# Prompt attention: the value products of the two older jobs ahead of this job's turns at every second job

## The chip, the cores and the metric

The kernel runs on one core of a Trainium2 chip. A core has engines that each work through a queue of their own, in order, and that hold each other back through semaphores: PE (TensorE, matrix products and transposes), DVE (VectorE), ACT (ScalarE), POOL (GpSimd) and SP (SyncE, which issues most DMAs). The metric is the device time of one execution in microseconds, as the median of several runs.

## The reference

One layer of a hybrid decoder trunk is computed for a prompt of 1024 tokens and for 8 sequences that decode one token each. From a projection of the input come, among others, the queries of 8 heads (64 wide) and, for 2 groups of 4 heads, keys and values of three attention branches. For the prompt, the part that matters here is, for each head h and each block of 128 queries:

```
selected : p = softmax(q k_sel^T * 0.125 - slope*dist, causal)           o_s = p v_sel
window   : p = softmax(q k_win^T * 0.125 - slope*dist, last 512 keys)    o_w = p v_win
compressed: p = softmax(q k_cmp^T * 0.125 - slope*dist, 63 block keys)   o_c = p v_cmp
out = g0 * o_c + g1 * o_s + g2 * o_w          (gates: sigmoid of a projection)
```

(With 16 key blocks of 64 and 16 to select, the selected branch of the prompt is plain causal attention.) Besides this stage there are the projections, the same attention for the 8 decode sequences over paged caches, a gated linear recurrence, the merge of the two branches, two layer norms and an MLP of width 4096.

## The kernel before, in words

The prompt's attention stage lies between about 219 us and 519 us of the profiled span. It is cut into 128 jobs, NJ = 16 * NQ with NQ = 8 query blocks. Job j decodes (`job(j)`) into a pair of heads (j // 32), a query block i (j // 4 % 8), a kind wc (j // 2 % 2) and which head of the pair (j % 2). Kind 0 is the selected branch with i + 1 key blocks of 128; kind 1 is the window branch with at most 5 key blocks, together with the 64 compressed keys. So two jobs that follow each other, an even one and the odd one behind it, are the two heads of the same block and kind; i runs from 0 to 7 over 32 jobs, and then the next pair of heads begins. In what follows "i small" means the jobs whose key blocks fit into one group of four: selected jobs with i up to 3, window jobs with i up to 2.

One job passes these steps:

- `scores(j)` on PE (L796 to L807): products of queries with keys into PSUM banks 0 to 3, with masks added by products with a unit matrix. It waits until the exponentials of the job that held the banks before are done.
- `maxima(j)` on DVE (L1585, L1591): row maxima of the scores in PSUM.
- `exp(j)` on ACT (L1278, L1284): exponentials with row sums, PSUM to SBUF.
- `scale(j)` on DVE (L1601 to L1607): reciprocal of the sums, probabilities times reciprocal and gate. It signals p_dve.
- `turn(j, gi)` on PE (L824): 128x128 transposes of the probabilities into PSUM bank 4 or 5, one call for each group of up to four key blocks. The first group waits for p_dve of its job, each group for the copy of the group two back, which held the same bank.
- the copy of the first group on ACT (L1306; it signals t_act) and of the second group on DVE (`second(j)`, L1619; it signals t_dve), PSUM to PT[j % 3] in SBUF.
- `pv(n)` on PE (L843), once for the two jobs 2n and 2n+1: products of the values with the turned probabilities, into PSUM bank 6 or 7. It waits for the t_act and the t_dve of job 2n+1. Every transposed block of the two jobs has one product, which the profile shows as two MATMUL records.
- `out(n)` on ACT (L1290) every fourth job: the finished 128x128 block to SBUF.

Nothing of this issues a DMA. The order on each engine is written out by hand. With four score banks, jobs of one bank have their scores four jobs ahead of their turns, jobs of two banks (larger i) two jobs ahead. In that two-bank part the queues hold, at step j:

- PE: scores(j+2), turn(j), and at even j pv(j/2 - 1), which is the pair of jobs j-2 and j-1
- DVE: maxima(j+2), scale(j+1), second(j)
- ACT: exp(j+1), copy of the first group of j, at every fourth job out

In the one-bank part it is scores(j+4), maxima(j+4), scale(j+3) and exp(j+3) instead. At j = 20, 36, 52, 68, 84 and 100 ACT stages the next 512 queries (`stage_q`, L1249, L1250) and DVE stages its share (`slope_row`, L1536, L1541) behind that job's step; at j = 2 the keys of the second group are staged in the same way.

In the profile's lines a turn can be told by its count of transposes (i + 1 for a selected job, 6 for a window job with i of 4 or more), and pv by its count of records (24 for two window jobs with i of 4 or more).

Of the kernel before, what the change touches and what calls it, by code (L numbers as in the profile page):

```python
# [142 lines left out]
def hybrid_step(nc, x_p, x_s, c_cmp, c_sel, c_win, state, table, w_in, cmp_w, cmp_pos, lb_logits, norm_g,  # L143
                w_br_a, w_br_b, w_out, ln1_g, ln1_b, w_up, w_down, ln2_g, ln2_b, consts, kpos, dbias, before_d,
                y_p, y_s_out, cmp_p, sel_p, win_p, hg_p, cmp_s, sel_s, win_s, hg_s):
    with ExitStack() as ctx:
# [19 lines left out]
        def mask(name, i=0, n=P):  # L166
            at = CONSTS[name][0] + i * n
            return masks[:, at:at + n]
# [122 lines left out]
        def job(j):  # L291

            pair, i, wc, two = j // 32, j // 4 % NQ, j // 2 % 2, j % 2
            return 2 * pair + two, i, wc

        def blocks(j):

            h, i, wc = job(j)
            if not wc:
                return [(0, P * b, P, P * b) for b in range(i + 1)]  # L300
            lo = max(0, i - 4)
            return [(1, P * b, P, P * (b - lo)) for b in range(lo, i + 1)] + [(2, 0, NCMP_P, P * (i + 1 - lo))]

        def groups(j):
            bl = blocks(j)
            return [bl[:4]] + ([bl[4:]] if len(bl) > 4 else [])
# [15 lines left out]
        def first_bank(j):  # L322

            return bank_at[j] % 4

        def held_by(j):

            return max((x for x in range(j) if bank_at[x] + 4 < bank_at[j + 1]), default=-1)

        def scored(j):  # L330

            return max(x for x in range(NJ) if held_by(x) <= j)
# [3 lines left out]
        def evacuations(gr):  # L336

            full = sum(n == P for _, _, n, _ in gr)
            return [(P, 0, P * full)] * (full > 0) + [(NCMP_P, P * full, P * (full + 1))] * (full < len(gr))

        def exps(j):

            return 6 * (j // 4) + (1, 2, 4, 6)[j % 4]
# [120 lines left out]
        def copied(i):  # L464

            mine = wsteps[i][1] in BY_ACT
            return (w_act if mine else w_dve), sum((s in BY_ACT) == mine for _, s in wsteps[:i + 1])
# [73 lines left out]
        def _(sp):  # L541
            def load_unit(n):
                v, c, m, _, _ = units[n]
                if n >= WR:
                    sp.wait_ge(*unit_done(n - WR))
                for half in range(2):
                    sp.dma_start(wring[:, n % WR, 4 * half:4 * half + 4, 0:m], v[half][:, :, c:c + m]
                                 ).then_inc(w_in_s[n % WR], 16)
# [163 lines left out]
        def _(pe):  # L712
# [54 lines left out]
            def scores(j):  # L767

                h, i, wc = job(j)
                if j % 16 == 0:  # L770
                    pe.wait_ge(q_s, 4 * (j // 16 + 1))
                    pe.wait_ge(q_row, 4 * (j // 16 + 1))
                if j % 64 == 0:
                    pe.wait_ge(ka_act, 2 * (h // 4 + 1))
                    pe.wait_ge(ka_dve, 4 * (h // 4 + 1))
                    pe.wait_ge(ka_pool, (2, 5)[h // 4])
                if j == 0:
                    pe.wait_ge(mk_act, 1)
                if j == 2:
                    pe.wait_ge(kc_act, 1)  # L780
                    pe.wait_ge(kc_dve, 2)
                    pe.wait_ge(ka_pool, 3)
                if held_by(j) >= 0:
                    pe.wait_ge(e_act, exps(held_by(j)))
                qa, qb = q1[h % 2][:, P * i:P * (i + 1)], q2[h % 2][0:65, P * i:P * (i + 1)]
                g = h // 4
                if not wc:
                    spans = [(0, g, k0, min(512, P * (i + 1) - k0), k0) for k0 in range(0, P * (i + 1), 512)]
                else:
                    lo, n = P * max(0, i - 4), P * min(i + 1, 5)  # L790
                    spans = [(1, g, lo + k0, min(512, n - k0), k0) for k0 in range(0, n, 512)]
                n = spans[-1][3] + spans[-1][4]
                adds = [(n - P, mask("causal"))] + ([(0, mask("winlow"))] if wc and i >= 4 else [])
                for br, g, k0, n, col in spans:
                    out = PS[:, first_bank(j) + col // 512, col % 512:col % 512 + n]
                    pe.matmul(out, qa, k1[:, br, g, k0:k0 + n], start=True, stop=False)  # L796
                    mine = [(c, m) for c, m in adds if col <= c < col + n]
                    mm = pe.matmul(out, qb, k2[br][g][0:65, k0:k0 + n], start=False, stop=True)  # L798
                    for c, m in mine:
                        mm = pe.matmul(PS[:, first_bank(j) + c // 512, c % 512:c % 512 + P], mask("ident"), m, start=False,  # L800
                                       stop=True, skip_group_check=True)
                if wc:
                    col = blocks(j)[-1][3]
                    cmp = PS[:, first_bank(j) + col // 512, col % 512:col % 512 + NCMP_P]
                    pe.matmul(cmp, qa, kc1[:, g, :], start=True, stop=False)
                    mm = pe.matmul(cmp, qb, kc2[0:65, g, :], start=False, stop=True)
                    mm = pe.matmul(cmp, mask("ident"), mask("cmpmask", i, NCMP_P), start=False, stop=True,  # L807
                                   skip_group_check=True)
                mm.then_inc(ss_ps, 1)

            def turn(j, gi):

                h, i, wc = job(j)
                if gi == 0:
                    pe.wait_ge(p_dve, j + 1)
                turned = first_group[j] + gi
                if turned >= 2:
                    before_j, before_gi = turned_by[turned - 2]
                    if before_gi:
                        pe.wait_ge(t_dve, second_groups[before_j + 1])  # L820
                    else:
                        pe.wait_ge(t_act, before_j + 1)
                for b, (br, k0, n, col) in enumerate(groups(j)[gi]):
                    mm = pe.transpose(PS[0:n, 4 + turned % 2, P * b:P * (b + 1)], probs(j, col, n), ident)  # L824
                mm.then_inc(t_ps, 1)

            def pv(n):

                h, i, wc = job(2 * n)
                g, j1 = h // 4, 2 * n + 1  # L830
                pe.wait_ge(t_act, j1 + 1)
                pe.wait_ge(t_dve, second_groups[j1 + 1])
                if wc == 0 and n >= 4:
                    pe.wait_ge(o_act, n // 2 - 1)
                bl = blocks(2 * n)
                for b, (br, k0, r, col) in enumerate(bl):
                    if br == 2:
                        v = vcN[:, g, :]
                    else:
                        at = 384 + 256 * br + HD * g  # L840
                        v = kvtok[:, k0 // P, at:at + HD]
                    for two in range(2):
                        mm = pe.matmul(PS[HD * two:HD * (two + 1), 6 + i % 2, 0:P], v[0:r, :],  # L843
                                       PT[(2 * n + two) % 3][0:r, b // 4, P * (b % 4):P * (b % 4 + 1)],
                                       start=(wc == 0 and b == 0), stop=(wc == 1 and b == len(bl) - 1),
                                       skip_group_check=True)
                mm.then_inc(pv_ps, 1)
# [4 lines left out]
            for j in range(NJ + 1):  # L852
                if j < NJ:
                    for x in range(scored(j - 1) + 1, scored(j) + 1):
                        scores(x)
                if j < NJ:
                    for gi in range(len(groups(j))):
                        turn(j, gi)
                if j >= 2 and j % 2 == 0:
                    pv(j // 2 - 1)  # L860


            pe.drain().then_inc(ph, 1)
# [285 lines left out]
            for t in range(NQ + 1):  # L1149
# [10 lines left out]
                else:  # L1160
                    for k in range(0, KD, 2):
                        for c in range(4):
                            j, half = c // 2, c % 2
# [994 lines left out]
```

## Time and profile before

| | us |
|---|---|
| median of 3 runs | 2449.97 (2449.36 to 2450.03) |
| the profiled execution | 2447.19 |
| its span | 2445.4 |
| PE busy | 2245.1 (92%) |
| DVE busy | 1087.1 (44%) |
| ACT busy | 725.4 (30%) |
| mean granted TensorE clock | 0.951 |

The span is the time from the first to the last instruction of the profiled execution. Busy time is the union of an engine's instructions; matrix products are pipelined, so a busy PE is not one at its peak. In the timeline each line has a start, a duration, engine, line of the kernel, operation and count of instructions merged; in brackets stands how long the engine had been idle and what ended the wait. A stretch of the span with a granted clock of 1.00 had TensorE at 2.4 GHz throughout.

### The profile page before, as it was taken

To read this page: it belongs to the slowest core of one execution; us is meant where nothing else is said; L and a number is where in the kernel's file an instruction comes from. 1 tells how busy PE (TensorE), PEld (TensorE's weight loads), DVE (VectorE), ACT (ScalarE), POOL (GpSimd) and SP (SyncE) were. 2 spreads that over 40 slices of the span, in tenths; PEclk is the share of its full clock that TensorE was granted. 3 is DMA by queue.
4 is the path that set the end of the run, shared out by engine and by line. 5 is a ranking of instruction groups with operands and counts; after the bars stand their busy time and mean duration, and the time that the engine had idled before them with its cause. 6 is when DMAs were issued, how large, how long until landed. Compare 5 with 4: busy or idle time off the path is not lost.

```text
span 2445.4 us, 32031 instructions
## 1 busy us (share of the span) xinstructions
PE 2245.1 (92%) x13402; PEld 1790.8 (73%) x13402; DVE 1087.1 (44%) x2073; ACT 725.4 (30%) x1355; POOL 73.6 (3%) x61
## 2 busy tenths in 40 slices
PE   7978999989879999996599999997999999999994
PEld 7967776769446667765388887446889889889883
DVE  2144788757420145556521121454444444444446
ACT  3113677645321133443211011223112112212217
POOL 0020000001100000000000000000000000000003
PEclk9985999999989999998599999998999999999997
DMA  4323000045631111101301112211111111111001
GB/s 150 62 42 132 1 1 2 1 138 196 216 119 35 36 35 28 36 11 36 104 26 52 29 49 64 92 36 61 44 35 61 43 35 61 44 35 60 27 18 70
DMA packets 148409, 141.92 MB, mean 58 GB/s; under 512 B 33001, under 2 KB 133953, under 8 KB 143914
## 3 DMA queue, kind: packets, MB, share of 16 engines
q1 hardware_dynamic: 143402, 106.06, 14.9%
q0 software_dynamic: 4864, 33.82, 4.1%
q8 instruction: 106, 1.74, 0.3%
q14 instruction: 37, 0.30, 0.0%
HBM read 130.63 MB, written 13.42 MB: 59 GB/s over the span
## 4 chain that ended last, share of the span: by engine, by line
PE 84%; DVE 7%; ACT 3%; DMA 3%; issue 2%; POOL 0%; SPq 0%; POOLq 0%; DVEq 0%; ACTq 0%
PE PS L674 41%; PE PS L707 14%; PE PS L1158 5%; PE PS L1132 4%; PE PS L843 3%; PE PS L910 2%; PE PS L824 2%; PE PS L796 1%; DMA arena<-in_cache_sel_kv,arena 1%; DVE arena L1591 1%; PE PS L895 1%; PE PS L752 1%; DVE arena L1607 1%; PE PS L1083 1%; PE PS L798 1%
## 5 line engine op out<-in xcount | busy, mean ns | idle before, releaser
L674 PE MATMUL PS<-x_low,w_high_mlp 128*128 128x344 f32 x1152 | 369.7, 321 | 0.0
L707 PE MATMUL PS<-xT,wring 128*128 128x344 f32 x1152 | 339.5, 456 | 1.5 <-DVEq L1814 1.5
L674 PE MATMUL PS<-w_down_high,hidden 128*128 128x512 f32 x1024 | 329.6, 397 | 9.9 <-DVE arena L2070 5.5
L707 PEld LDWEIGHTS PS<-xT,wring 128*128 128x128 f32 x1152 | 219.2, 191 | 115.1 <-issue 1.9
L674 PE MATMUL PS<-x_high,w_high_mlp 128*128 128x344 f32 x768 | 247.0, 322 | 5.8 <-DVE w_low L687 5.8
L674 PE MATMUL PS<-x_high,w_low 128*128 128x344 f32 x768 | 246.6, 321 | 0.0
L674 PEld LDWEIGHTS PS<-w_down_high,hidden 128*128 128x128 f32 x1024 | 193.5, 189 | 67.9 <-DVE arena L2070 20.1
L2070 DVE TENSOR_TENSOR arena<-arena,PS 128x512 f32<-128x512 f32 x256 | 175.1, 686 | 143.2 <-PE PS L674 143.2
L674 PEld LDWEIGHTS PS<-x_low,w_high_mlp 128*128 128x128 f32 x1152 | 218.3, 190 | 2.7
L674 PE MATMUL PS<-w_down_low,hidden 128*128 128x512 f32 x512 | 202.0, 394 | 0.0
L674 PEld LDWEIGHTS PS<-x_high,w_high_mlp 128*128 128x128 f32 x768 | 145.2, 189 | 7.3 <-issue 6.7
L674 PEld LDWEIGHTS PS<-x_high,w_low 128*128 128x128 f32 x768 | 145.0, 189 | 0.0
L674 PE MATMUL PS<-x_high_merge,w_high_mlp 128*128 128x344 f32 x384 | 129.8, 338 | 14.6 <-DVE x_low L1939 13.6
L1236 ACT ACTIVATE arena<-PS 128x344 f32<-128x344 f32 (+1 forms) x105 | 47.3, 457 | 313.5 <-PE PS L707 209.7
L674 PE MATMUL PS<-x_high_merge,w_low 128*128 128x344 f32 x384 | 123.9, 323 | 0.0
L1478 ACT ACTIVATE w_down_high<-arena 128x2048 fp32r<-128x2048 f32 x16 | 30.7, 1916 | 295.5 <-PE PS L674 295.5
L687 DVE TENSOR_TENSOR w_low<-wring,w_high_mlp 128x1024 fp32r<-128x1024 f32 x48 | 58.4, 1219 | 131.7 <-ACT w_high_mlp L681 129.0
L1158 PE MATMUL PS<-arena 128*128 128x512 f32 x256 | 111.1, 593 | 1.8 <-DVE arena L1957 1.8
L674 PEld LDWEIGHTS PS<-w_down_low,hidden 128*128 128x128 f32 x512 | 96.9, 189 | 21.2
L824 PE MATMUL PS<-consts_sb,arena 128*128 128x128 f32 (+1 forms) x592 | 91.9, 286 | 13.3 <-DVE arena L1607 13.0
L681 ACT ACTIVATE w_high_mlp<-wring 128x1024 fp32r<-128x1024 f32 x48 | 50.1, 1047 | 163.6 <-DMA wring<-in_w_in 117.4
L1591 DVE TENSOR_REDUCE arena<-PS 128x1 f32<-128x640 f32 (+7 forms) x128 | 89.1, 698 | 17.2 <-PE PS L800 16.9
(327 smaller groups left out, 3570.1 us busy)
## 6 DMA issues: line engine op xcount, KB each, us to landing
wring<-in_w_in SPq DMA_DIRECT2D x100, 256.0 KB, 3.3
wring<-in_w_up SPq DMA_DIRECT2D x64, 256.0 KB, 3.2
arena<-in_w_down SPq DMA_DIRECT2D x16, 1024.0 KB, 4.9
arena<-in_x_prompt SPq DMA_DIRECT2D x16, 512.0 KB, 5.4
out<-arena SPq DMA_DIRECT2D x9, 512.0 KB
arena<-in_cache_win_kv SPq DMA_DIRECT2D x8, 512.0 KB, 4.5
arena<-in_w_out SPq DMA_DIRECT2D x2, 2048.0 KB, 8.8
out<-in_cache_win_kv SPq DMA_DIRECT2D x1, 4088.0 KB
```

Of the source, the lines that this page charges most:

```text
L674: mm = pe.matmul(out, w, x, start=(k == 0 and i == 0), stop=(k == tiles - 1 and i == 2))
L681: act.activation(dst[:, :, 0:m], wring[:, n % WR, :, 0:m], ACT.Copy).then_inc(wh_act, 1)
L687: dve.tensor_tensor(wl[:, n % WR, :, 0:m], wring[:, n % WR, :, 0:m], high[:, :, 0:m].bitcast(F32), ALU.subtract).then_inc(wl_dve, 1)
L707: mm = pe.matmul(unit_out(x, m, cn), wring[:, n % WR, k, 0:m], xT[:, k, c0:c0 + cn], start=(k == 0), stop=(k == KD - 1))
L824: mm = pe.transpose(PS[0:n, 4 + turned % 2, P * b:P * (b + 1)], probs(j, col, n), ident)
L843: mm = pe.matmul(PS[HD * two:HD * (two + 1), 6 + i % 2, 0:P], v[0:r, :], PT[(2 * n + two) % 3][0:r, b // 4, P * (b % 4):P * (b % 4 + 1)], ...
L910: mm = pe.matmul(PS[:, 4 + 2 * (b % 2) + c, 0:256], cw2[:, c, 4 * half + q, :], xt2[:, n % 2, 256 * (4 * c + q):256 * (4 * c + q + 1)], st ...
L1132: mm = pe.matmul(PS[:, 4 * (s % 2) + 2 + ab, 0:cn], wring[:, n % WR, 4 * ab + k, :], a[:, k, c0:c0 + cn], start=(k == 0), stop=(k == 3))
L1158: mm = pe.matmul(PS[:, 2 * (t % 2) + half, :], mT[:, k, P * t:P * t + P], wo[:, k, 512 * half:512 * (half + 1)], start=(k == 4), stop=(k = ...
L1236: act.activation(dst[0:m, c0:c0 + cn], unit_out(3 * n + ci, m, cn), fn).then_inc(u_act, 1)
L1591: dve.tensor_reduce(nm[:, 0:1], sc[:, 0:n], AX.X, ALU.max, negate=True).then_inc(m_dve, 1)
L2070: dve.tensor_tensor(y, y, PS[:, 5 + d % 3, :], ALU.add).then_inc(dn_dve, 1)
```

## The change

At an even job from 2 on, the call of pv for the two older jobs is issued ahead of this job's turns instead of behind them. Nothing else is touched: the same instructions with the same waits stand in PE's queue in another order, and the queues of the other engines stay as they are.

```
                 if j < NJ:
                     for x in range(scored(j - 1) + 1, scored(j) + 1):
                         scores(x)
+                if j >= 2 and j % 2 == 0:
+                    pv(j // 2 - 1)
                 if j < NJ:
                     for gi in range(len(groups(j))):
                         turn(j, gi)
-                if j >= 2 and j % 2 == 0:
-                    pv(j // 2 - 1)
```

## Rows read from the trace of the kernel before

**Rows 1.** Windows, the whole attention stage: busy us (instructions) by engine, granted clock, DMA

```profile
219.50:519.00 299.50, 273.91 (x2512) 212.75 (x2512) 240.35 (x673) 198.36 (x594) 2.02 (x2) 0.96 0.01 1
```

**Rows 2.** Waits in the attention stage: total us, times, longest us

```profile
PE PS L824 <- DVE arena L1607: 13.0, 28, 1.1
...
PE PS L843 <- ACT arena L1306: 7.6, 11, 1.6
...
PE PS L843 <- DVE arena L1619: 2.5, 4, 0.7
```

**Rows 3.** Chain of waits from 360 to 369 us (jobs 60 to 62)

```profile
361.65 1.09 PE PS L824 x8
362.74 1.61 PE PS L843 x24
...
365.67 0.23 DVE arena L1585
...
366.96 0.62 DVE arena L1607
...
367.62 1.04 PE PS L824 x6
```

**Rows 4.** Timeline of DVE, 328.7 to 372 us: copies of second groups

```profile
344.16 0.42 DVE L1619 COPY arena<-PS 128x256 f32<-128x256 f32 x1
...
355.49 0.55 DVE L1619 COPY arena<-PS 128x384 f32<-128x384 f32 x1
...
361.51 0.47 DVE L1619 COPY arena<-PS 128x128 f32<-128x128 f32 x2
...
367.48 0.68 DVE L1619 COPY arena<-PS 128x512 f32<-128x512 f32 x1
```

**Rows 5.** Timeline of PE, 361 to 368.7 us: weight load of job 62's second group

```profile
368.22 0.17 PEld L824 LDWEIGHTS PS<-consts_sb,arena 128*128 128x128 f32 x2 [0.18 <-DVE arena L1619]
```

**Rows 6.** Groups by form, attention stage: smallest second copies, mean ns

```profile
L1619 DVE COPY arena<-PS 128x128 f32<-128x128 f32 x40 | 11.3, 283 | 1.9 <-PE PS L824 1.9
L1619 DVE COPY arena<-PS 64x128 f32<-64x128 f32 x40 | 10.9, 273 | 0.0
```

**Rows 7.** Timelines of PE and DVE: staging at job 52

```profile
337.67 0.87 PE L824 MATMUL PS<-consts_sb,arena 128*128 128x128 f32 x6
338.47 1.68 PE L843 MATMUL PS<-arena 128*64 128x128 f32 x24
...
337.53 0.47 DVE L1619 COPY arena<-PS 128x128 f32<-128x128 f32 x2
...
339.56 0.42 DVE L1619 COPY arena<-PS 128x256 f32<-128x256 f32 x1
```

**Rows 8.** Timelines of PE and ACT, 300 to 326 us: jobs 34 to 38

```profile
304.40 0.42 PE L824 MATMUL PS<-consts_sb,arena 128*128 128x128 f32 x2
...
306.45 0.39 PE L824 MATMUL PS<-consts_sb,arena 128*128 128x128 f32 x2
306.77 0.81 PE L843 MATMUL PS<-arena 128*64 128x128 f32 x8
...
304.86 0.43 ACT L1306 ACTIVATE arena<-PS 128x128 f32<-128x128 f32 x2
305.19 0.27 ACT L1290 ACTIVATE aT<-PS 128x128 f32<-128x128 f32 x1
305.37 0.47 ACT L1284 ACTIVATE arena<-PS,arena 128x256 f32<-128x256 f32 x1
...
306.23 0.43 ACT L1306 ACTIVATE arena<-PS 128x128 f32<-128x128 f32 x2
```

**Rows 9.** Page: granted clock in 40 slices; PE timeline; windows, 456 to 464 us

```profile
PEclk9985999999989999998599999998999999999997
...
455.83 0.66 PE L843 MATMUL PS<-arena 128*64 128x128 f32 x8 [1.60 <-ACT arena L1306]
...
456.00:464.00 8.00, 7.86 (x59) 5.37 (x57) 6.46 (x21) 6.45 (x24) 0.00 (x0) 0.79 0.00 1
```

More of the change, by code:

```diff
@@ L855, in _ @@
                         scores(x)
+                if j >= 2 and j % 2 == 0:
+                    pv(j // 2 - 1)
                 if j < NJ:
@@ L858, in _ @@
                         turn(j, gi)
-                if j >= 2 and j % 2 == 0:
-                    pv(j // 2 - 1)
             pe.drain().then_inc(ph, 1)
```

## The prediction

> **What bounds the kernel now.** I read the windows of the attention stage first: in 299.5 us PE is busy for 273.9, DVE for 240.4 and ACT for 198.4 [rows 1]. PE pauses for 25.6 us in all, so a loss or gain of about 1% of the run is what an order of PE's queue can move here. The waits say for what it pauses: 13.0 us ahead of transposes, for the scaled probabilities (L1607); 7.6 us ahead of the value products, for ACT's copy of the turned probabilities (L1306); 2.5 us there for DVE's copy (L1619) [rows 2]. The chain of waits then shows that PE is not the limit at large i, though it is 91% busy; a loop over PE and DVE is. From the turn of job 60 at 361.65 to that of job 62 at 367.62 it runs: turn(60), pv for jobs 58 and 59 (1.61 us), scores(63), which end where the maxima of job 63 start at 365.67, then scale(62), which ends at 366.96 + 0.62 = 367.58, and 0.04 us later turn(62) [rows 3]. These 5.97 us are the period of two jobs. The reader is to see that pv stands inside this loop: it delays scores(63), for which DVE waits.
>
> **The change.** pv issues matrix products alone; no DMA and no queue of SP or POOL is touched. What moves is the call of pv on PE from behind turn(j) to ahead of it, at each even j from 2 to 126 (the last call, behind job 127, has no turn to pass).
>
> What it takes away: scores(63) follow turn(60) at once, so maxima(63) and scale(62) come 1.61 us earlier after that turn. What it puts in its place: the next pv (jobs 60 and 61) now stands ahead of turn(62), and it waits for the copies of job 61. The second group of job 61 is copied by DVE, whose queue holds maxima(63), scale(62), second(61) in this order. So the value products can't start when the scaled probabilities are there, as the turn could, but one copy later. Behind the waiting pv stand turn(62) and scores(65) in PE's queue; ACT's copy and DVE's second copy of job 62 wait for the one, maxima(65) for the other. The new loop is turn(60), scores(63), maxima(63), scale(62), second(61), pv, turn(62): the old loop with the same parts, each pv one period later, plus the copy.
>
> Could PE be later than that copy, so that it costs nothing? From the end of scores(63), DVE needs 367.58 - 365.67 = 1.91 us for maxima and scale [rows 3] and 0.58 more for the copy; PE has turn(61) and scores(64), about as much as turn(60) with 1.09 and scores(63) with 1.32 (from pv's end at 362.74 + 1.61 = 364.35 to 365.67) [rows 3], which makes 2.41 at most. It arrives before the copy is done, and by more than these 0.08 us, as both figures hold a tail in which PE has begun the next work.
>
> Cost of the copy at large i: it starts at 367.48, 0.10 us before the scaling's end by the chain, so a copy of d us puts d - 0.10 into the loop. By width [rows 4, 6]: selected job with i = 4: 0.28 - 0.10 = 0.18; i = 5: 0.32; i = 6: 0.45; i = 7: 0.68 - 0.10 = 0.58, of which 0.18 was paid before, as the second group of turn(62) waited for that very copy [rows 5], so 0.40. Window jobs with i = 3: 0.27 - 0.10 = 0.17; i = 4, 5, 6: two copies in 0.47, so 0.37 each (with i = 7 the copy is waited for in either order, at the border to the next pair of heads). Sum for a pair of heads: 0.18 + 0.32 + 0.45 + 0.40 + 0.17 + 3 x 0.37 = 2.63 us; for four pairs 10.5 us. Bounds: 0, if PE is always later, and 13.7 us with whole durations and 0.18 off once a pair. I take 10.5, since the one period that the rows show has PE earlier.
>
> Staging at i = 5 (jobs 20, 52, 84): there DVE, not PE, leads: second(52) stood behind scale(53) only and began at 339.56, and the staging follows it. In the new order turn(52) comes after the second copy of job 51 (337.53 + 0.47 = 338.00), the value products (1.6 us) and itself 0.8 us, so second(52) starts at about 340.45 [rows 7]. That is 0.9 us later, 0.37 of it counted above: 0.5 us three times, 1.5 us.
>
> Small i: these jobs have no second copy, and pv waits for ACT's copy of the odd job, which stands in ACT's queue behind exponentials. In the old order the turn lay over that wait. The case that the rows show: turn(34) at 304.40; its copy at 304.86, out, exponentials, and the copy of job 35 at 306.23, done at 306.66; pv (0.74 us to the next scores) stood behind turn(36) at 306.45 [rows 8]. In the new order turn(36) comes after 306.66 + 0.06 + 0.74 = 307.46: a period of 3.06 instead of 2.05 us, 1.0 more. There are six such steps in a pair of heads (jobs 2 to 12 of it). PE already waited for such a copy ahead of pv 11 times [rows 2], about 3 a pair, and where it waits anyway only the overlap with the turn goes. So I charge three of the six: 3 x 1.0 x 4 = 12 us. Bounds: 0 (DVE and ACT have work stored up and PE catches up) and 6 x 1.0 x 4 = 24 us.
>
> Sum: 10.5 + 1.5 + 12 = 24 us. The profiled execution took 2447.19 us (span 2445.4 and 1.8 around it), so it would become 2471.2; the median of the runs shown stands 2.8 us above that execution, so the forecast for the median is 2449.97 + 24 = 2474.0.
>
> **The rivals.**
>
> The gap is filled (faster). pv runs while PE would wait for the scaled probabilities, and scores(63) come 1.61 us sooner. This is so wherever second(j-1) and ACT's copy end before PE has done the scores ahead of them; it decides in favour of the change if PE's turn and scores last longer than DVE's maxima, scale and copy. Price: at most the 13.0 us of waits for L1607 [rows 2], 2449.97 - 13 = 2437. For it: the two stretches are near each other, 2.41 against 2.49 us. Against it: the copy stands behind the scaling in DVE's queue by program order, whatever the durations, and window jobs, with 6 transposes a turn, are shorter on PE than the turn used above.
>
> No change: DVE was idle in front of the maxima while pv ran (its maxima of job 63 start only when scores(63) end [rows 3]), and if that slack takes up the copy, the time stays within 3 us, at 2450. Against it: the slack lies in the same loop; when pv leaves one stretch it comes back in the other.
>
> Only the jobs at large i lose: 10.5 + 1.5 = 12 us, 2462. For it: at small i the scores are four jobs ahead, so a late turn need not make DVE wait.
>
> The clock falls more often. In the stage it was at its full 2.4 GHz from about 250 us on, apart from one fall: in 456 to 464 us the granted clock was 0.79, with part of it at 1.2 GHz, after PE had waited for 1.60 us behind a staging [rows 9]. That is 0.21 x 8 = 1.7 us of clock lost. The new order makes this wait longer by the turn that stood ahead of it. With one such fall at each of seven stagings (six of queries, one of keys): 7 x 1.7 = 12 us on top, 2486.
> The Trainium skill, in "TensorE: Matmul & The Clock Gate", section "A second HAM failure mode: psum-queue depth-cycling", says that a kernel whose matmul groups are parted by frequent short pauses had its clock go down and up again and lost throughput by it. By that rule the longer pauses would bring the 2486 of this rival; this trace agrees in one place only, the 0.79, and has many periods with pauses of about half a microsecond at 1.00.
>
> **How the numbers follow.** Forecast 0.55; only large i loses 0.18; clock 0.12; no change 0.08; filled gap 0.07. The first three are slower, 0.85; faster 0.07; same 0.08 (0.2%, or 4.9 us, is about what a measurement can tell from no change). The range reaches from 2456, half of the large-i loss alone, to 2488, the clock's case and a little of the small-i bound: it leaves out the two rivals that aren't slower and little else. The predicted time is 2474.
>
> **What would show it.** Right: the attention stage lasts about 323 us instead of 299.5; PE's waits for L1607 ahead of transposes nearly vanish at even jobs and waits of about 0.5 to 1 us for L1619 ahead of pv take their place, some 28 times; waits for L1306 ahead of pv grow from 7.6 to around 20 us; in DVE's timeline second(61) ends right before pv starts, and the maxima wait less for scores while the second copies of even jobs wait for turns. The small-i term is wrong if the jobs up to i = 2 take as long as before. All of it is wrong if pv starts without a wait for L1619, or the stage gets shorter.

## The result: 1.35% slower, two thirds of it pauses of PE and one third its clock

| | before | changed |
|---|---|---|
| median | 2449.66 us (4 runs, 2445.91 to 2450.03) | 2483.53 us (4 runs, 2472.93 to 2487.57) |
| ratio | 1 | 1.0135, 95% interval 1.0101 to 1.0169 |
| the profiled execution, its span | 2447.19, 2445.4 us | 2481.49, 2479.7 us |
| mean granted clock of it | 0.951 | 0.944 |

The change makes the kernel slower, as forecast, by 34 us where 24 were expected; the range (2456 to 2488) holds the median. The changed kernel's four runs lie further apart than the four of before, and in step with the clock: 2472.93 us at 0.948, 2487.57 at 0.940.

The windows of the attention stage of the changed kernel (columns as in [rows 1]; the last value product ends at 552.15 us instead of 518.82, so the window ends later too):

```profile
219.50:553.00 333.50, 285.57 (x2509) 224.49 (x2510) 244.38 (x673) 196.61 (x594) 2.02 (x2) 0.91 0.01 1
```

Against [rows 1] the window is 34.0 us longer; 33.3 us of that are the stage, the rest lies behind its end. In the window PE pauses for 333.50 - 285.57 = 47.9 us instead of 25.6 and is busy for 285.57 - 273.91 = 11.7 us more with the same instructions. Up to the end of the stage it is 22.0 us more of pauses and 11.4 us more of work. DVE's and ACT's busy times hardly move. Nothing was added to PE, so I put its longer busy time down to its clock: 0.91 in the stage instead of 0.96. The times of the runs agree: between the two runs named above 0.001 of clock goes with about 1.8 us, so a mean clock of 0.943 in the changed kernel's four runs, where 13 later runs of before have 0.950, makes 12 us or so, by estimate. Pauses and clock make up the loss of the stage.

Where the pauses went, by the groups by form (PE's value products and transposes) and the waits of the stage:

```profile
L824 PE MATMUL PS<-consts_sb,arena 128*128 128x128 f32 x528 | 89.2, 295 | 1.1 <-DVE arena L1607 0.6 <-ACT arena L1306 0.6
L843 PE MATMUL PS<-arena 128*64 128x128 f32 x1056 | 80.0, 299 | 38.3 <-ACT arena L1306 16.5 <-issue 11.9 <-DVE arena L1619 9.7
...
ACT arena L1306 <- PE PS L824: 127.4, 89, 4.6
...
DVE arena L1619 <- PE PS L824: 32.3, 33, 3.6
```

The transposes wait no longer for the scaled probabilities: 0.6 us instead of 13.0 [rows 2]. In their place the value products wait for 38.3 us instead of 10.7, of which [rows 2] has 7.6 and 2.5. The waits that the view calls "issue" are waits for the second copy too: in the timelines each of these 15 value products starts 0.10 us after the end of such a copy on DVE, and each of the 16 that are listed for L1619 0.15 us after it. What now stands behind the waiting pv shows up as waits of others: DVE's second copy waits 32.3 us for turns (1.9 before), and ACT's first copy 127.4 (87.6 before).

The chain of waits around jobs 58 to 60 of the changed kernel (start, us, what):

```profile
370.98 1.23 DVE arena L1591
...
372.31 0.03 DVE arena L1607
372.34 0.69 issue
373.04 0.49 DVE arena L1619 x2
...
373.66 1.68 PE PS L843 x24
375.34 1.02 PE PS L824 x8
```

This is the loop that the prediction drew: maxima, scaling, the second copy of job 59, and only then the value products, the turn of job 60 behind them. In [rows 3] the turn followed the scaling at once. The view calls the scaling "issue" here, but DVE's timeline has it at 372.31 for 0.81 us, up to the copy.

To compare kernels at equal clock I use blocks: from the start of the scaling (line L1607 of before) of a query block's first job to that of the next block's, in the second pair of heads. These are differences of starts in the timeline of DVE, in us; a star marks a block with part of it at 1.2 GHz.

| kernel | i=0 | 1 | 2 | 3 | 4 | 5 | 6 | 7 |
|---|---|---|---|---|---|---|---|---|
| before | 4.08 | 7.06 | 5.18 | 9.95 | 10.28 | 12.03 | 11.81 | 11.99 |
| changed | 4.28 | 7.40 | 7.19* | 10.91 | 10.59 | 13.63 | 12.38 | 12.55 |
| e1, large i only | 4.28 | 6.94 | 5.18 | 9.94 | 10.43 | 13.62 | 12.39 | 12.56 |
| e2, small i only | 4.09 | 7.44 | 6.22 | 10.92 | 10.59 | 12.04 | 11.80 | 11.98 |
| e3, changed, copy first | 3.30 | 7.08 | 9.29* | 12.80* | 10.11 | 14.58* | 11.10 | 10.95 |
| e5, large i only, copy first | 3.30 | 6.88 | 5.18 | 10.14 | 9.58 | 14.58* | 11.11 | 10.95 |
| e6, before, copy first | 3.41 | 7.04 | 7.85* | 11.58* | 10.88 | 12.36 | 12.63 | 12.85 |
| e7, e5 and early staging | 3.30 | 5.71 | 6.48 | 9.88 | 9.58 | 10.49 | 11.11 | 10.95 |
| e9, before, halved staging | 4.09 | 5.90 | 6.48 | 9.70 | 10.28 | 11.15 | 11.94 | 11.99 |
| e10, changed, pauses filled | 4.28 | 7.55 | 6.23 | 11.09 | 10.87 | 16.90* | 12.43 | 12.60 |

### The profile page after: what moved, and what is told of

It is laid out like the page before. It is cut to its first block, busy times and chain, and to the rows that moved or that the text cites. A ratio compares the mean times of both kernels' runs of the same rounds, so it can differ in the third digit from the quotient of the medians.

```text
span 2479.7 us, 32031 instructions
## 1 busy us (share of the span) xinstructions
PE 2255.6 (91%) x13402; PEld 1803.0 (73%) x13402; DVE 1092.1 (44%) x2073; ACT 723.4 (29%) x1355; POOL 73.7 (3%) x61
## 4 chain that ended last, share of the span: by engine, by line
PE 84%; DVE 5%; ACT 4%; DMA 3%; issue 3%; POOL 0%; SPq 0%; POOLq 0%; DVEq 0%; ACTq 0%
PE PS L674 41%; PE PS L707 14%; PE PS L1132 4%; PE PS L1158 4%; PE PS L843 4%; PE PS L824 3%; PE PS L910 2%; DMA arena<-in_cache_sel_kv,arena 2%; PE PS L796 1%; PE PS L895 1%; PE PS L798 1%; PE PS L752 1%; PE PS L1083 1%; DMA arena<-in_x_prompt 1%; DVE arena L1591 1%
## 5 line engine op out<-in xcount | busy, mean ns | idle before, releaser
L843 PE MATMUL PS<-arena 128*64 128x128 f32 (+1 forms) x1184 | 93.0, 301 | 38.3 <-ACT arena L1306 16.5
L843 PEld LDWEIGHTS PS<-arena 128*64 128x64 f32 (+1 forms) x1184 | 70.3, 148 | 53.2 <-issue 30.7
L1306 ACT ACTIVATE arena<-PS 128x512 f32<-128x512 f32 (+4 forms) x152 | 70.0, 477 | 127.7 <-PE PS L824 127.4
```

Of the source, the lines that this page charges most:

```text
L1306: ins = act.activation(PT[j % 3][0:r, 0, c0:c1], PS[0:r, 4 + first_group[j] % 2, c0:c1], ACT.Copy)
```

## The experiments

My theory: at large i the price is DVE's second copy, which stands behind the scaling and now in the loop; at small i it is ACT's copy of the odd job, which the turn had covered; and the longer pauses behind the stagings bring falls of the clock. The rivals stand in each expectation. Ratios are against runs of the kernel before on the same chip, with a 95% interval.

**e1 and e2: one part of the change alone.**

```diff
-                if j >= 2 and j % 2 == 0:
+                ahead = j >= 2 and len(groups(j - 1)) > 1      # e2: == 1
+                if j >= 2 and j % 2 == 0 and ahead:
                     pv(j // 2 - 1)
                 if j < NJ:
                     for gi in range(len(groups(j))):
                         turn(j, gi)
+                if j >= 2 and j % 2 == 0 and not ahead:
+                    pv(j // 2 - 1)
```

> The call of pv is moved ahead of the turns only where the odd job before has a second group (large i, 36 of the 63 steps with a turn to pass); at small i the order is that of before. Theory (at large i the price is DVE's second copy, which stands behind the scaling and now in the loop): the blocks i = 4 to 7 become longer by 0.3, 0.5, 0.6 and 0.6 us a pair of heads as in the changed kernel at full clock, and by some 1.1 us more at the three stagings with i = 5, so 8 + 3 = 11 us, and up to 4 us of clock: 2460 to 2465. Rival (each moved call costs the same on PE, whatever its copies): 36 of 63 of the changed kernel's 34 us, 2469. Rival (the filled gap gains at large i and only small i loses): at or under 2450.

> The call of pv is moved only where the odd job before has one group (small i); at large i the order is that of before. Theory (the price here is ACT's copy of the odd job, which the turn covered before, and longer pauses behind the staging with i = 1, after which the clock falls): blocks i = 0 to 3 longer by 0.2, 0.35, about 1 and 0.95 us a pair of heads, 10 us in all, and some 10 us of clock falls: 2458 to 2472, with falls of the granted clock behind jobs 36, 68 or 100. Rival (each moved call costs the same): 27 of 63 of 34 us, 2465, and without falls of the clock. Together with the run that moves only the others the differences should add up to the changed kernel's 34 us within 6.

Measured: e1 2468.67 us (ratio 1.009, 1.0066 to 1.0113), e2 2468.74 us (1.0067, 1.004 to 1.0094), before 2449.79. The two differences add up to 37.8 us, the changed kernel's to 33.9, within the 6 that were allowed. The blocks are as expected: e1 has those of the changed kernel at i = 5 to 7 and those of before at i = 1 to 3, e2 the other way round. i = 4 grows in both, by 0.15 and 0.31, and the 0.20 at i = 0 comes with e1's moves. From the start of job 32's scaling to that of job 64's, where the clock does not fall in before, e1 or e2, PE is busy for 65.8, 64.9 and 65.8 us: the moved calls lengthen its pauses and not its work. e1's time is over its range, e2's within; both move with the clock: the eight runs of e1 lie between 2459.49 us at a clock of 0.950 and 2483.12 at 0.938, those of e2 between 2456.30 at 0.951 and 2472.63 at 0.943. In e2's profiled run (2458.76) the falls that I expected behind jobs 36, 68 and 100 did not come, though the pauses were there. The pv behind the staging of job 68 and the window with it:

```profile
388.16 0.66 PE L843 MATMUL PS<-arena 128*64 128x128 f32 x8 [2.46 <-ACT arena L1309]
...
388.00:396.00 8.00, 6.60 (x61) 4.81 (x62) 6.65 (x20) 5.72 (x23) 0.00 (x0) 1.00 0.01 3
```

So a pause may let the clock fall or not, from run to run. By total time alone an equal cost per moved call (2469 and 2465) can't be ruled out; the blocks rule it out: the two calls in a block cost 0.01 us at i = 0, 0.38 at i = 1 and 1.04 at i = 2 in e2.

**e3 and e6: the copy ahead of the scaling, with the change and without it.**

```diff
+                if j % 2:
+                    second(j)
                 for x in range(scored(j - 2) + 1 if j else scored(-1), scored(j - 1) + 1):
                     scale(x)
-                second(j)
+                if j % 2 == 0:
+                    second(j)
```

> The changed kernel, and besides at odd jobs DVE's second copy ahead of the scaling instead of behind it. Theory (the copy behind the scaling is the whole price at large i): pv now waits for maxima and copy alone and runs beside the scaling, so the period of jobs 60 to 62 falls below that of before, to where PE has no pause (about 5.5 us); the large-i loss of 8 to 11 us goes and up to 10 us come back, the small-i loss and its clock falls stay: 2450 to 2472, at least 10 us under the changed kernel. Rival (the price at large i lies in PE's order itself, not in that copy): 2480 or more, as DVE's scaling comes later.

> The kernel before, and only DVE's second copy ahead of the scaling at odd jobs; pv stays behind the turns. Theory (the two belong together; alone the copy only delays the scaling, which stands in the loop of before): every period at large i longer by the copy, 0.2 to 0.6 us, about 10 us in all, less where turn's second group had waited for it: 2453 to 2462. Rival (the earlier copy is a gain by itself and the move of pv adds nothing): under 2447, with i = 6 and 7 at 11 us.

Measured: e3 2460.53 us (1.0059, 1.0037 to 1.0081), e6 2465.71 us (1.0073, 1.0049 to 1.0096). The same edit of DVE's queue takes 23 us from the changed kernel and adds 17 us to the kernel before; so it is neither good nor bad by itself. e6 lies over its range of 2453 to 2462. Its blocks at large i grow by 2.6 us a pair of heads, about the 10 us in all that I expected; but in its profiled run the clock also fell for 10.2 us behind the stagings at jobs 36, 68 and 100, each time after a pause of 1.61 us, where before had one shorter fall after pauses of the same length. With pv ahead, i = 6 and 7 take 11.10 and 10.95 us, against 12.38 and 12.55 in the changed kernel and 11.81 and 11.99 before: the gap that the change was to fill is filled once the copy isn't behind the scaling. The timelines of DVE and PE of e3 at the same place as above:

```profile
367.43 1.23 DVE L1591 TENSOR_REDUCE arena<-PS 128x1 f32<-128x1024 f32 x1 [0.47 <-PE PS L800]
368.57 0.47 DVE L1619 COPY arena<-PS 128x128 f32<-128x128 f32 x2
...
369.15 0.81 DVE L1607 TENSOR_SCALAR arena<-arena 128x1024 f32<-128x1024 f32 x1
...
369.41 1.68 PE L843 MATMUL PS<-arena 128*64 128x128 f32 x24
371.02 0.66 PE L824 MATMUL PS<-consts_sb,arena 128*128 128x128 f32 x4
```

The copy is done at 369.04; pv starts at 369.41 without a wait and runs beside the scaling, which ends at 369.96. The turn of job 60 finds its probabilities ready at 371.02. What stays of the loss in e3 is small i and the stagings, with many starred blocks.

**e5: the copy first, and pv ahead at large i only** (the edits of e1 and e3 together).

> pv ahead of the turns at large i only, as in the run that moved only those, and DVE's second copy ahead of the scaling at odd jobs. Theory (gain where the copy comes first, loss at small i and behind stagings): blocks i = 4, 6 and 7 as in the run with the copy first (10.1, 10.9 and 11.0 us against 10.3, 11.8 and 12.0 before), i = 5 with staging still over 14 us against 12.0, i = 1 to 3 as before: 2440 to 2456, under that run's 2460.5 by the small-i loss of some 9 us. Rival (the gain of that run came from the mix at small i): at or over 2460.

Measured: 2443.65 us (0.9974, 0.996 to 0.9987), faster than before by about 0.26%. i = 0, 4, 6 and 7 gain; i = 5 with its staging takes 14.58 us instead of 12.03 and holds a fall of the clock in each of three pairs of heads.

**e4: ACT's copy ahead of the exponentials at small i.**

```diff
+                early = j % 2 == 1 and len(groups(j)) == 1
                 for x in range(scored(j - 2) + 1 if j else scored(-1), scored(j - 1) + 1):
-                    exp(x)
+                    if not early:
+                        exp(x)
                 act.wait_ge(t_ps, first_group[j] + 1)
...
+                for x in range(scored(j - 2) + 1 if j else scored(-1), scored(j - 1) + 1):
+                    if early:
+                        exp(x)
```

> The changed kernel, and besides at odd jobs with one group ACT's copy of the turned probabilities ahead of the next exponentials instead of behind them. Theory (at small i the loss is the wait for that copy behind the exponentials): the blocks i = 0 to 3 come back to within 1 us a pair of heads of before, so 6 to 9 us less than the changed kernel, and less clock lost: 2460 to 2475. Rival (the exponentials that now come later hold up the scaling as much): no gain, 2480 or more.

Measured: 2470.15 us (1.0082, 1.0054 to 1.0109), 13 us under the changed kernel. In the last pair of heads, where no block at small i was starred, i = 2 and 3 take 5.39 and 9.83 us (before 5.18 and 9.95 in the second pair, e2 6.22 and 10.92); but i = 0 and 1 take 4.71 and 7.42, no better than in the changed kernel. So ACT's copy behind the exponentials is the price at i = 2 and 3, and not at the border of a pair of heads and behind its staging.

**e8, e7 and e9: the stagings in two halves.** e8 has this alone on the changed kernel, e9 on the kernel before; e7 has it with the edits of e5, and at large i ahead of the copies of the even job.

```diff
-            def stage_q(n):
+            def stage_q(n, heads=(0, 1)):          # slope_row likewise
...
-                if j % 16 == 4 and 1 <= j // 16 < 7:
-                    stage_q(j // 16 + 1)
+                if j % 16 in (4, 8) and 1 <= j // 16 < 7:
+                    stage_q(j // 16 + 1, (j % 16 // 4 - 1,))
```

> The changed kernel, and only the stagings in two halves four jobs apart (jobs 4 and 8 of each 16). Theory (the clock falls come with the long pause behind a whole staging, which the change made longer): granted clock back to about 0.950 and 8 to 14 us less than the changed kernel, 2466 to 2476. Rival (the falls come with the many pauses ahead of pv at every even job): clock stays at 0.940 to 0.945, 2478 or more.

> As the run with pv ahead at large i only and the copy first, and each staging in two halves four jobs apart, at large i placed ahead of the copies of the even job, where ACT and DVE wait for the turn that pv now delays. Theory (the loss at i = 5 is staging in the loop, and the pauses behind it let the clock fall): i = 5 with staging comes to 11 to 12 us, fewer falls of the clock, 2425 to 2442. Rival (staging costs its whole work wherever it stands): i = 5 stays over 13.5 us, 2440 or more.

> The kernel before, and only the stagings in two halves four jobs apart: how much of the gain of the run with early halves belongs to staging alone. Theory (in the old order staging fills pauses at i = 5, so it costs little there; the pause of 1.60 us behind a whole staging at i = 1 goes): 0 to 6 us under before, 2443 to 2450. Rival (the whole gain of that run is staging's, not the order of pv and copy): 2432 or less.

Measured: e8 2475.63 us (1.0102, 1.0072 to 1.0133), clocks 0.944 to 0.950; e7 2428.90 us (0.9918, 0.9893 to 0.9944); e9 2440.58 us (0.997, 0.9961 to 0.998). e8 came 8 us under the changed kernel by the medians, though the intervals of the two ratios overlap, and the clock came only half of the way back: the falls moved from i = 2 to i = 3, and those at i = 5 are gone. e9 gained 7.6 us, more than the 6 that I allowed. In the profiled runs its stage is 3.8 us shorter, of which 2.6 lie at i = 5 (three times 11.15 instead of 12.03); where the rest of the median's gain lies I did not find out. Theory and rival of e9 both missed their numbers. e7 is another 11.7 us under e9; this is the order of pv and copy together with the earlier place of the stagings, and no run separates the two. In e7 the blocks hold no star from the second pair on, and i = 5 takes 10.49 us. PE's windows and waits from 219.5 to 500 us, shortly before the end of its attention stage:

```profile
219.50:500.00 280.50, 267.14 (x2488) 211.49 (x2488) 240.01 (x662) 194.07 (x592) 2.02 (x2) 0.95 0.01 1
...
PE PS L843 <- ACT arena L1312: 9.4, 19, 1.2
```

PE pauses for 13.4 us in this stretch; the value products wait almost only for ACT's copies (1.1 us for DVE's). e7 beats both kernels.

**e10: the pauses filled with work.** The added products compute nothing that is used. As they write into pv's bank, pv's wait for that bank (`o_act`) comes ahead of them.

```diff
+                if wc == 0 and n >= 4:
+                    pe.wait_ge(o_act, n // 2 - 1)
+                for _ in range(14 if j1 % 16 == 5 else 4):
+                    pe.matmul(PS[:, 6 + i % 2, 256:384], mask("ident"), mask("causal"), start=True, stop=True,
+                              skip_group_check=True)
                 pe.wait_ge(t_act, j1 + 1)
                 pe.wait_ge(t_dve, second_groups[j1 + 1])
-                if wc == 0 and n >= 4:
-                    pe.wait_ge(o_act, n // 2 - 1)
```

> The changed kernel with added work: 4 small matrix products (128x128 bf16, into columns of the bank that nothing reads) ahead of the waits of each pv, 14 at the pv behind a staging, so that PE works in most of each pause. Theory (the clock falls come with PE's pauses ahead of pv): granted clock 0.949 or more and 2462 to 2474, although work is added. Rival (the falls do not hang on these pauses): clock as in the changed kernel, 0.940 to 0.945, and 2483 or more, as 63 x 4 products of some 0.1 us come on top.

Measured: 2475.66 us (1.0108, 1.0086 to 1.0129), clocks 0.949 to 0.953. With 336 small products more the run is no longer than the changed kernel's: its median is 8 us shorter, but the intervals of the two ratios overlap. The clock is back at that of before; no run of the changed kernel is above 0.948. From the second pair on no block at small i is starred any more; at i = 5 each of three still is. The time missed my range by 1.7 us. The pv behind the staging of job 36, in the changed kernel and in e10, with the windows around them:

```profile
317.69 0.66 PE L843 MATMUL PS<-arena 128*64 128x128 f32 x8 [2.46 <-ACT arena L1306]
...
316.00:324.00 8.00, 6.31 (x44) 4.53 (x44) 6.03 (x19) 5.70 (x22) 0.00 (x0) 0.79 0.01 2
```

```profile
316.61 0.94 PE L834 MATMUL PS<-masks 128*128 128x128 bf16 x14
319.24 0.66 PE L846 MATMUL PS<-arena 128*64 128x128 f32 x8 [1.69 <-ACT arena L1309]
...
316.00:324.00 8.00, 6.03 (x64) 4.56 (x64) 7.08 (x20) 6.53 (x23) 0.00 (x0) 1.00 0.00 0
```

In the changed kernel PE paused for 2.46 us, against 1.60 at the same place of a pair of heads before [rows 9], and the clock fell; with the products in front the pause is 1.69 and the clock stays at 2.4 GHz. With the clocks of the four runs on either side this speaks for the falls at small i hanging on PE's pauses. One profiled run alone would not show it, as e2 kept its clock at 2.46 us and e6 lost it at 1.61. Whether the 14 products behind a staging or the 4 ahead of every other pv did it was not tried. At i = 5 the longest pause is another: there the scores of job 56 wait for exponentials that stand behind ACT's staging, and no product was put ahead of those. The timelines of PE, DVE and ACT of the changed kernel behind the staging of job 52, and below them the same wait in e10:

```profile
354.01 0.50 PE L796 MATMUL PS<-k_high_twice,q_high_low 128*128 128x512 f32 x1 [2.25 <-ACT arena L1284]
...
350.03 0.42 DVE L1619 COPY arena<-PS 128x256 f32<-128x256 f32 x1 [0.98 <-PE PS L824]
...
353.99 0.17 DVE L1601 RECIPROCAL arena<-arena 128x2 f32<-128x2 f32 x1 [0.31 <-ACT arena L1284]
...
352.78 0.80 ACT L1284 ACTIVATE arena<-PS,arena 128x640 f32<-128x640 f32 x1
```

```profile
355.05 0.80 PE L796 MATMUL PS<-k_high_twice,q_high_low 128*128 128x512 f32 x1 [2.23 <-ACT arena L1287]
```

This pause was left as it was. In e10's profiled run the clock fell at it in each of three pairs of heads; in the changed kernel's it fell in the first and the third, and not in the second, whose rows stand above. In e7 and e8, where staging is halved, both the pause and the fall are gone at i = 5.

## Why the prediction was right or wrong

**The loop and its new member: right.** pv left the stretch between the turn and the scores, came back ahead of the next turn, and took DVE's second copy into the loop. e3 and e6 show it from both sides. The rival of the filled gap was right in its condition, as e3 at large i shows; here the copy's place behind the scaling kept the condition from holding.

**The large-i term: too large.** I had 2.63 us a pair of heads, of which 0.17 belongs to the copy of the window jobs with i = 3. The blocks give 0.31 + 0.57 + 0.56 for i = 4, 6 and 7 and, in the last pair, which has no staging at i = 5, 11.63 - 11.15 = 0.48: 1.92 us. For i = 6 alone the sum had 0.45 + 0.37 = 0.82, measured 0.57; only i = 7 came out over its 0.40, with 0.56. Why a copy costs less than its length less 0.10 us was not tried.

**The staging at i = 5: too small.** I had 0.5 us each, beside the copies; the second pair's block grew by 13.63 - 12.03 = 1.60, less the 0.48 above 1.1 us. The step was right as far as it went: second(52) waits 0.98 us for the late turn, and DVE's staging stands behind it. But ACT's staging stands behind ACT's copy of the same turn. It ends with DVE's, at 352.75 us against 352.82, and the exponentials of job 54 come only behind it: the scaling of job 54 waits another 0.31 us for them, and the scores of job 56 wait 2.25 us (rows with e10). I had followed DVE's queue alone.

**The small-i term: about right in size, in part by luck.** I charged 3 us a pair; the blocks show 0.20 + 0.34 + 0.96 at i = 0, 1 and 3 and in e2, at full clock, 1.04 at i = 2: 2.5 us. The step that I had taken for the whole came as drawn: from the start of turn(34) to that of turn(36) the changed kernel takes 2.93 us, where I had 3.06 and before has 2.05. But the six steps are not alike. In e2 the next one, behind the staging, grows by 2.3 us and two others get shorter, so that three of six was a guess that came out. And by e4 ACT's copy is the price at i = 2 and 3; at the step of jobs 34 to 36 its earlier place takes back half (2.50 us), and the blocks i = 0 and 1 gain nothing by it.

**The sum.** At full clock that is 4 x (1.92 + 2.5) + 3 x 1.1 = 21 us, by the pauses 22.0, against the 24 of the forecast. Counted by e1 and e2 instead of by blocks, the moves at large i cost 1.8 us a pair without the staging and those at small i 2.7. That the sum comes so near to the pauses is luck in part: large i was taken too large, the staging too small, and three of six steps at small i was a guess.

**The clock: the step that failed.** It stood outside the sum, as a rival of 0.12 with 12 us and 2486. It came: 11.4 us of longer busy time in the profiled run, and the median of 2483.5 lies by that rival, not by the forecast. The range held because it had been drawn as far as this rival; the sum itself put the clock at nothing. Before, pauses of 1.60 us stood behind three stagings, with one fall, the one of [rows 9]; I took this one place for too little to put a fall into the sum. The changed kernel has six of 2.24 to 2.46 us, three ahead of pv and three ahead of scores, and at five of them the clock fell in the profiled run; a sixth fall came at a pause of 1.73 us near the end of the stage. The rival itself saw only the waits ahead of pv and not those ahead of scores. The Trainium skill, in "TensorE: Matmul & The Clock Gate", section "A second HAM failure mode: psum-queue depth-cycling", tells of one kernel in which short pauses between matmul groups came so often that its clock went down and up, with throughput lost to it. e10 agrees in part: filled pauses brought a mean clock of 0.943 in the changed kernel's four runs to 0.951. But here the falls came at the few long pauses and not at the many short ones (last section).

**What it was to show.** The stage lasts 333 us, where 323 were to show. Right: waits for L1607 ahead of transposes nearly vanish (0.6 us), those for L1306 ahead of pv grow (16.5 us), and second copies wait for turns (33 times, 32.3 us). Nearly right in count: pv waits 31 times for a second copy instead of some 28, 16 times under L1619 (9.7 us) and 15 times under "issue" (11.9 us), for 0.2 to 1.7 us each where I had 0.5 to 1.

## What to carry to other kernels

Before an instruction group is moved ahead to fill a wait, look at where its own inputs stand in the other engines' queues: if the last of them stands behind the result that is being waited for, the group ends up behind that wait, and the loop grows. At large i, moving both together (e5) gained 0.26%, while either one alone lost (e1 0.9%, e6 0.73%); with the stagings halved and moved as well (e7) the gain is 0.8%. And where a pause of PE grows, look for a fall of the granted clock at that place before: it tells that the longer pause may be paid twice.

## What the runs showed of the hardware

In the twelve profiled runs, between 255 us and the end of the attention stage, the clock fell 34 times, each time at a pause of PE of 1.6 us or more: the fall began between the start of the pause and 2 us after its end. Of 30 pauses of 2.2 to 2.5 us 24 went with a fall, of 23 pauses of 1.6 to 1.9 us 10, of 47 pauses between 1.0 and 1.55 us none. The length of a pause doesn't settle it: e2 has three of 2.46 us without a fall, the changed kernel five falls at six of 2.24 to 2.46, e6 three falls at three of 1.61, and e10 none at three of 1.69. These are counts over one kernel and its variants, and no run varied a pause alone. A fall lasted 3.4 to 17 us.

Small products without any use, put ahead of pv's waits, raised the mean clock from 0.943 to 0.951 and did not make the run longer. Runs of a kernel whose falls come by chance lie far apart: 24 us between the eight runs of e1, in step with clocks from 0.938 to 0.950. The ten runs of e9, whose profiled run has no pause over 1.2 us and no fall between 255 us and the end of the stage, lie within 5 us.
